# Attention's softmax maxima: two of three key parts on the two row halves of TensorE

## The edit

A new tile `KM` holds, on rows 64 to 127, a copy of the high parts of keys 384 to 767, written by VectorE once per layer while the keys are prepared. In each `max` call the first key part is multiplied on rows 0 to 63 and the second on rows 64 to 127, each with the queries' high parts on the same rows; the low parts of these 768 keys no longer enter the maximum. The third part is multiplied on all 128 rows as before.

```diff
+        KM = sb("KM", [P, NKV, GRP], F32R)
...
                         if n < 2:
                             pe.wait_ge(k_act, len(K_BANKS))
-                        else:
+                        elif n == 2:
+                            pe.wait_ge(km_done, 1)
+                        if n >= 2:
                             pe.wait_ge(mx_read, n - 1 if n < early else n)
...
                             for c in range(3):
-                                last = nc.tensor.matmul(ps[:, bank + c, 0:GRP], QH[:, p % 3, blk // 2, col:col + P],
-                                                        KH[:, g, GRP * c:GRP * c + GRP], start=True, stop=True)
+                                r = (slice(0, HD), slice(HD, P), slice(0, P))[c]
+                                keys = KM[r, g, :] if c == 1 else KH[r, g, GRP * c:GRP * c + GRP]
+                                last = nc.tensor.matmul(ps[:, bank + c, 0:GRP], QH[r, p % 3, blk // 2, col:col + P], keys,
+                                                        start=True, stop=True)
                         last.then_inc(mx_product, 1)
...
                 for j in range(len(K_BANKS)):
                     dve.wait_ge(k_act, j + 1)
+                    if j == 2:
+                        nc.vector.tensor_copy(KM[HD:P], KH[0:HD, :, GRP:2 * GRP]).then_inc(km_done, 1)
                     nc.vector.tensor_copy(KO[0:HD, :, 256 * j:256 * j + 256], KH[0:HD, :, 256 * j:256 * j + 256]).then_inc(k_dve, 1)
```

More of the change, by code:

```diff
@@ L1260, in attention @@
         cache_in, on_in, kv_out = sem("cache_in"), sem("on_in"), sem("kv_out")
-        ones_done, k_split, k_turned, k_act, k_dve = (sem(n) for n in ("ones_done", "k_split", "k_turned", "k_act", "k_dve"))
+        ones_done, k_split, k_turned, k_act, k_dve, km_done = (
+            sem(n) for n in ("ones_done", "k_split", "k_turned", "k_act", "k_dve", "km_done"))
         turned, turn_copied = sem("turned"), sem("turn_copied")
```

## The program it belongs to

```python
def block_attention(q, k, v):
    ...
    scale = HEAD_DIM ** -0.5
    def one_block(qblk):
        s = jnp.einsum('bqkgd,bskd->bkgqs', qblk, k, preferred_element_type=jnp.float32) * scale
        p = jax.nn.softmax(s, axis=-1).astype(v.dtype)
        return jnp.einsum('bkgqs,bskd->bqkgd', p, v)
    o = lax.map(one_block, qb)
    return o.transpose(1, 0, 2, 3, 4, 5).reshape(B, Lq, D_ATTN)

def trunk_layer(x, ...):
    ...  # modulation, w_in product, pooling branch, q/k norms and rotary
    o_attn = block_attention(q_r, k_all, v_all)
    ...  # DeltaNet branch
    y = jnp.einsum('ble,ed->bld', gates * branches, w_out)
```

## The kernel as it stood

| what | before |
|---|---|
| median of 3 runs | 2008.02 us |
| profiled execution, its own time | 2006.43 us |
| its span in the trace | 2004.8 us |
| TensorE busy (PE) | 1781.9 us, 89% |
| VectorE busy (DVE) | 973.1 us, 49% |
| ScalarE busy (ACT) | 620.1 us, 31% |
| GpSimd busy (POOL) | 983.2 us, 49% |
| maxima's reduction, L1574, x128 | 172.7 us busy, 1355 ns each, 122.6 us idle ahead of it on TensorE's L1490 |
| one multiplication of the maxima, L1490, x384 | median 338 ns (331 to 668) |
| attention of the first layer | about 605 to 850 us |
| TensorE busy from 720 to 800 us | 77.18 us of 80.00, granted clock 1.00 |
| TensorE busy from 600 to 640 us | 25.29 us of 40.00, granted clock 0.57 |

### One profiled run, no edit

How to read it: one execution, slowest core, us unless ns; L and a number is a source line. 1 busy time by engine, 2 the same in 40 slices (tenths; PEclk the granted TensorE clock), 3 DMA queues, 4 the chain that set the end, 5 groups by cost and what they waited for, 6 DMA issues and landing times. The chain is left out here.

```text
span 2004.8 us, 49273 instructions
## 1 busy us (share of the span) xinstructions
PE 1781.9 (89%) x21724; PEld 1464.4 (73%) x21724; DVE 973.1 (49%) x1308; ACT 620.1 (31%) x1216; POOL 983.2 (49%) x894
## 2 busy tenths in 40 slices
PE   4999999899986999959759999998999869999598
PEld 3889999789974455538638899997999745455386
DVE  2745227255435886551127452272554368865511
ACT  4313211333312444441043132112333124444410
POOL 1003690477623878872210046904766238788722
PEclk8899999999996999989969999998999969999899
DMA  9202122100000010022292021221000000100222
GB/s 339 93 23 67 43 77 77 46 20 10 5 6 17 6 48 22 11 105 85 85 341 74 23 67 43 77 77 46 20 10 5 6 17 6 48 22 11 105 85 84
DMA packets 70992, 117.78 MB, mean 59 GB/s; under 512 B 10096, under 2 KB 42096, under 8 KB 70768
## 3 DMA queue, kind: packets, MB, share of 16 engines
q1 hardware_dynamic: 69840, 114.18, 16.7%
q10 hardware_dynamic: 928, 0.34, 0.1%
HBM read 95.03 MB, written 19.47 MB: 57 GB/s over the span
## 5 line engine op out<-in xcount | busy, mean ns | idle before, releaser
L1379 POOL TENSOR_TENSOR attn_accp<-attn_accp,attn_pr 128x1024 f32<-128x1024 f32 x112 | 269.1, 2403 | 49.8 <-ACT attn_pr L1433 43.3
L93 PE MATMUL ps<-h_hi,in_w_hi 128*128 128x384 f32 (+1 forms) x816 | 275.9, 338 | 5.0 <-DVE h_lo L456 4.9
L94 PE MATMUL ps<-h_lo,in_w_hi 128*128 128x384 f32 (+1 forms) x816 | 274.5, 336 | 0.0
L95 PE MATMUL ps<-h_hi,in_w_lo 128*128 128x384 f32 (+1 forms) x816 | 274.4, 336 | 0.0
L1574 DVE TENSOR_REDUCE attn_ql<-ps 128x1 f32<-128x1152 f32 x128 | 172.7, 1355 | 122.7 <-PE ps L1490 122.6
L1433 ACT ACTIVATE attn_pr<-ps 128x512 f32<-128x512 f32 x292 | 158.6, 595 | 189.6 <-PE ps L1526 185.5
L882 POOL TENSOR_TENSOR delta_ML<-delta_EA,local 128x256 f32<-128x256 f32 x180 | 129.2, 741 | 96.6 <-PE ps L917 96.4
L93 PEld LDWEIGHTS ps<-h_hi,in_w_hi 128*128 128x128 f32 (+1 forms) x816 | 150.2, 184 | 13.2 <-issue 6.7
L1151 DVE TENSOR_TENSOR delta_TR<-delta_TR,ps 128x512 f32<-128x512 f32 x144 | 98.3, 686 | 120.0 <-PE ps L917 120.0
L94 PEld LDWEIGHTS ps<-h_lo,in_w_hi 128*128 128x128 f32 (+1 forms) x816 | 150.0, 184 | 3.9
L95 PEld LDWEIGHTS ps<-h_hi,in_w_lo 128*128 128x128 f32 (+1 forms) x816 | 150.0, 184 | 3.9
(11 more groups left out here) (245 smaller groups left out, 3897.4 us busy)
## 6 DMA issues: line engine op xcount, KB each, us to landing
in_w<-in_w_in SPq DMA_DIRECT2D x22, 1024.0 KB, 5.9
zz<-in_w_mod SPq DMA_DIRECT2D x8, 2048.0 KB, 13.5
gates<-in_gate SPq DMA_DIRECT2D x48, 192.0 KB, 1.9
attn_gt<-gates SPq DMA_DIRECT2D x34, 256.0 KB, 2.6
z<-in_w_mod SPq DMA_DIRECT2D x4, 2048.0 KB, 10.1
out_w<-in_w_out SPq DMA_DIRECT2D x16, 512.0 KB, 6.7
out_y<-out_y SPq DMA_DIRECT2D x10, 512.0 KB, 2.9
delta_GB<-gc_rows SPq DMA_DIRECT2D x36, 128.0 KB, 2.9
```

What stands on the lines that cost most here:

```text
L93: nc.tensor.matmul(out, a_hi(i), b_hi(i), start=(i == 0), stop=False)
L94: nc.tensor.matmul(out, a_hi(i), b_lo(i), start=False, stop=False)
L95: last = nc.tensor.matmul(out, a_lo(i), b_hi(i), start=False, stop=(i == n - 1))
L1379: nc.gpsimd.tensor_tensor(acc, a, pr[:, n % 4], ALU.add).then_inc(pool_added, 1)
```

## Forecast, written ahead of the run

TensorE was taken to bound attention's steady part. Per call, 0.176 us saved against 0.18 to 0.40 us for two tile changes, likeliest net 0.09 us, 10 us in 112 calls, gave 2018 us, range 1989 to 2034.

## Timing with the edit

The kernel now needs 1.6% more time.

The changed kernel takes 2043.93 us (median of 4 runs, 2039.29 to 2048.18) against 2008.86 us beside it. The ratio is 1.0163, 95% interval 1.0125 to 1.0202: 33 us slower, with 25 to 41 us inside the interval. The time lies above the stated range.

What follows compares the result with a forecast made beforehand.

Steps and rivals of the forecast that it cites:

- TensorE bounds attention, and what a call takes goes into the end: Steady part of attention: TensorE sets the time, waiting only 4.7 us in 198 us; call time passes on nearly one for one.
- The copy on VectorE costs nothing: Key copy on VectorE: it falls into VectorE's idle time before the first maximum and should cost nothing.
- The two halves run at once and save one spacing of 0.176 us: Maxima calls: the first two multiplications run at once, saving one 0.176 us spacing, 19.7 us in 112 steady-part calls.
- A change of the tile's shape keeps the weight load from being hidden: Each maxima call: two added changes at 0.09 to 0.2 us each; net 0 to 25 us, likeliest 10 us, in 112 calls.

## Review

### Why the prediction was wrong

The main cause is the changes of TensorE's tile shape. Each maxima call goes from the full tile (scores) to row halves and back to the full tile, and each such change takes 0.19 us; the two halves running at once save only 0.17 us. From the start of the last score to the start of the weighted values a call took 0.86 us before and 1.07 us after. Over all 112 calls of the steady parts the growth is 24.2 of the 32.7 us by which the kernel became slower. A kernel with the same matmuls and the same data, but with the full-tile part first, had 0.88 us there and was 13.0 us slower than the kernel before (2019.67 us), 10.0 us of it in its calls; one with the same two changes and both halves on the same rows had 1.24 us and was 54.4 us slower (2065.26 us). One whose two parts were contracted over 65 rows, which keeps the full tile, had 0.85 us.

- **TensorE bounds attention, and what a call takes goes into the end: right.** TensorE still waits for the maxima's reduction only 6.0 us between 640 and 852 us, and VectorE's wait for TensorE's maxima grew from 122.6 to 163.6 us.
- **The copy on VectorE costs nothing: right.** It takes 554 ns once per layer. A kernel that has the copy and halves in the opening's eight calls alone spends 36.00 and 36.01 us in the openings, one that has the copy with full tiles there 34.56 and 33.65 us, as the kernel before (34.88 and 33.63).
- **The two halves run at once and save one spacing of 0.176 us: right.** They start 0.01 us apart, and putting both on the same rows lengthened the call by 0.17 us. The Trainium skill, page "TensorE: Matmul & The Clock Gate", section "Part 3: Packing small matmuls — row/col tiling", says the same of distinct row groups, with a start 4 ns apart.
- **A change of the tile's shape keeps the weight load from being hidden: right in kind, mis-sized.** The prediction set 0.09 to 0.2 us for a change and took a net 0.09 us per call, 10 us in all, as likeliest; a change measures 0.19 us and the net is 0.216 us per call, 24.2 us. The range for this term, 0 to 25 us, did hold it, just under its upper end. The likeliest value was too low because a change was read from one place, the 0.09 us by which the weighted values start late. That is one side of a change only. The load that then stands alone, some 0.1 us, shows up at the next start: from a full-tile matmul whose own load was hidden to the weighted values it is 0.27 us, from one whose own load was not hidden it is 0.38 us. The Trainium skill, page "TensorEngine Tiling (Array Packing)", section "Key Properties", states that "Changing tiling mode (not just tile) drains the TensorE"; the runs agree, with 0.19 us for each change. They also agree with "not just tile": with all three parts on halves the third load went into rows in use and still ran 0.18 us ahead of its matmul.
- **The granted clock was left out of the sum: this is what put the time outside the range.** The terms above make about 2033 us from 2008.86; the rest, 8.5 us give or take 8, was no term at all. In the first 60 us of the two steady parts the granted clock was 0.92 and 0.88 where it was 0.97 before, and the openings ran at 0.50 throughout where they had 0.54 and 0.63. The openings grew by 1.11 and 2.37 us. In the steady parts every matmul outside the maxima calls was set against the same one at 2.4 GHz in these traces: 3.2 us were lost in each, all of it in stretches at 1.2 GHz, none at 2.4 GHz. The clock falls without any change of the tile too: the kernel with 65 rows had a mean clock of 0.938 where the one before had 0.946, and was 7.4 us slower with calls as short as before. Halves in the opening alone cost 7.6 us, again with unchanged calls in the steady part. For the kernel with the full tile first and for one with all three parts on halves, what is left beside the calls is 3.0 and -0.6 us, each give or take 5 us, so there it is not clear of the noise.

What stays open: why the clock rises later. In the opening it is no matter of the shape, since the 65-row kernel stood at 0.50 there too, and not one of the copy, since the kernel with the copy and full tiles in the opening kept 0.59 and 0.63. What is left there is the contraction over fewer rows, with the other numbers that it yields; no run tells these two apart. And restoring the opening alone brought nothing back: with full tiles there and halves in the steady part the kernel took 2045.22 us, 33.0 us over the kernel before, and the first 60 us of the steady part stood at 0.89.

### What to carry to other kernels

Packing two matmuls on row halves saves one spacing of the stream, and it costs a change of the tile's shape at each side that borders on another shape; here 0.17 us against 0.19 us for each change. One pair does not pay for even one change: where a change of shape stood behind the call anyway, the call was still 0.02 us longer than before, and no kernel here was faster. By these numbers several pairs in a row would be needed (an estimate; no run has them). So sort the matmuls by shape, and put the odd one next to its own kind: the order alone took the call from 1.07 to 0.88 us where 64-column multiplications follow. Look at every neighbour that the call has: ahead of a transposition on the full tile the same order left 0.17 us of growth. Cost a change by both of its sides, the late start and the unhidden load behind it, and look at the granted clock of the stretch before and after as a term of its own.

### What the runs showed of the hardware beyond this

- A contraction over 65 rows uses the full tile and streams like 128 rows: three such matmuls cover 0.68 us where three over 128 rows cover 0.69 us, and their loads stay hidden. Here one row more is cheaper than a tile that fits.
- A weight load into rows in use is hidden if the shape stays, on halves as on the full tile (0.18 and 0.24 us ahead of the matmul). The Trainium skill, page "TensorE: Matmul & The Clock Gate", section "The mechanism", says that loads overlap running matmuls "only when row_grp differs"; here the measurement decides: same rows, same shape, and the load is hidden. The same section's other wording, that a load into the background weight buffer may be pulled ahead, fits these rows.
- Putting the first two parts of the opening's eight calls per layer on row halves (with the copy) and leaving the steady part as it was took the granted clock of the next 60 us from 0.97 to 0.92 and 0.87 and cost 4 to 11 us.
